# Reordered first transfers and inputs laid out in runs, in an eight-core decoder-layer kernel

## What was changed

- The x blocks, the memory and `w_in`, `w_xk`, `w_xv` are laid out in DRAM by block or column group, so that each transfer reads one run in every partition.
- At the start, x block 1 and 2 are issued when x block 0 has landed, the K weights when the V weights have landed, and the Q weights when the K weights have. The B, C and X weights are issued one block earlier each.
- In a context block the sum, reciprocal root and normalisation of the next block stand after the first two V tiles and no longer after all (three).
- The attention's score banks are taken from the banks that the last three convolution groups don't use; the output sums take the others.
- The exponential of the small table `xtab` stands before attention batch 8 and no longer before batch 0.
- Some buffers after the first move by 64 bytes.

```diff
-    w_in_d = din_w("w_in", [1024, 3072])
+    w_in_d = din("w_in", [6 * 128, 8 * 512])
...
         if kind == "c":
-            return [("sq", j + 1)] + vs + [("st", j + 1), ("ln", j + 1), ("h", j + 1)] + ks
+            return [("sq", j + 1)] + vs[0:2] + [("st", j + 1), ("ln", j + 1), ("h", j + 1)] + vs[2:] + ks
...
+    S_BANK = [b for b in range(8) if b // 2 not in {bank_no[NB - 1, what, 3] // 2 for what in "BCX"}][0:4]
+    O_BANK = [b for b in range(8) if b not in S_BANK]
...
             for h in range(2):
-                take(2 * (n % 2) + h)
+                take(S_BANK[2 * (n % 2) + h])
...
-            b0 = 4 + 2 * (bt["grp"] % 2)
+            b0 = O_BANK[2 * (bt["grp"] % 2)]
...
-        act.wait_ge(d_xtab, 16)
-        a.activation(out=xtab, in_=xtab, func=AF.Exp).then_inc(s_T, 1)
...
+                if n == 8:
+                    act.wait_ge(d_xtab, 16)
+                    a.activation(out=xtab, in_=xtab, func=AF.Exp).then_inc(s_T, 1)
...
         def load_w(k):
-            c0 = 512 * W_COL[k]
-            g.dma_start(out=w_in3[k], in_=w_in_d[:, :, c0:c0 + 512]).then_inc(d_win[k], 16)
+            r0 = 128 * W_COL[k]
+            g.dma_start(out=w_in3[k], in_=w_in_d[r0:r0 + 128, :].rearrange("p (a b) -> p a b", a=8)).then_inc(d_win[k], 16)
...
         load_w(G_V)
+        pool.wait_ge(d_win[G_V], 16)
         load_w(G_K)
         h_of(0)
+        pool.wait_ge(d_win[G_K], 16)
+        load_w(G_Q)
         for j in range(NB):
             for what, k in orders[j]:
                 if what == "h":
                     h_of(k)
-                    if k in (2, 3, 4, 5):
-                        load_w((G_Q, G_B, G_C, G_X)[k - 2])
+                    if k in (2, 3, 4):
+                        load_w((G_B, G_C, G_X)[k - 2])
...
-            src = memT if k == "m" else xT[:, :, BL[k][2]:BL[k][2] + BL[k][3]]
-            sy.dma_start(out=v3(out, 8), in_=src).then_inc(d, 16)
+            c0 = 0 if k == "m" else 8 * sum(BL[j][3] for j in range(k))
+            src = memb if k == "m" else xb[:, c0:c0 + 8 * BL[k][3]]
+            sy.dma_start(out=out, in_=src).then_inc(d, 16)
...
         load_x(0)
         sy.dma_start(out=vecs, in_=vecs_d[:, :]).then_inc(d_vecs, 16)
+        sp.wait_ge(d_x[0], 16)
         load_x(1)
         load_x(2)
```

More of the change, by code:

```diff
@@ L54, in build_program @@
     xT = din("xT", [1024, 4096]).rearrange("(c p) t -> p c t", p=128)
-    memT = din("memT", [1024, 256]).rearrange("(c p) t -> p c t", p=128)
+    xb = din("xb", [128, 8 * sum(n for _, n in CTX + OWN)])
+    memb = din("memb", [128, 8 * 256])
     tbh = din("tbh", [128, 24 * 256])
@@ L61, in din_w @@
         return din(name, shape).rearrange("(kc p) n -> p kc n", p=128)
-    w_in_d = din_w("w_in", [1024, 3072])
+    w_in_d = din("w_in", [6 * 128, 8 * 512])
     w_out_d = din_w("w_out", [1024, 1024])
     w_xqT_d = din_w("w_xqT", [1024, 1024])
-    w_xk_d = din_w("w_xk", [1024, 1024])
-    w_xv_d = din_w("w_xv", [1024, 1024])
+    w_xk_d = din("w_xk", [4 * 128, 8 * 256])
+    w_xv_d = din("w_xv", [4 * 128, 8 * 256])
     w_xo_d = din_w("w_xo", [1024, 1024])
@@ L103, in build_program @@
     hN = [sb(f"hN{i}", (160000, 167424)[i], 8 * MAXN, BF16) for i in range(2)]
[L104 to L110, removed]
+    vst = [sb(f"vst{i}", off, 512, BF16) for i, off in enumerate((166336, 173760, 174784, 199360, 200384, 201408, 202432, 203456))]
+    c_sb = sb("c_sb", 175872, MAXN)
+    ub = v3(sb("ub", 177472, 4 * 400), 4)
+    t1 = sb("t1", 183872, MAXN)
+    rstd1 = sb("rstd1", 185472, MAXN)
+    wm3 = [v3(sb(f"wm{i}", 187072 + 4096 * i, 8 * 256, BF16), 8) for i in range(2)]
+    memn = sb("memn", 195264, 8 * 256, BF16)
     memn3 = v3(memn, 8)
@@ L505, in qk @@
                         rows = slice(64 * h, 64 * h + 64)
-                        m = t.matmul(bank(2 * (n % 2) + h, u["n"], 256 * ui + u["col"]),
+                        m = t.matmul(bank(S_BANK[2 * (n % 2) + h], u["n"], 256 * ui + u["col"]),
                                      lhsT=kT3[rows, bt["hp"], cols(k0, u["d"], 128)],
@@ L510, in qk @@
             for h in range(2):
-                free[2 * (n % 2) + h] = (s_e, n + 1)
+                free[S_BANK[2 * (n % 2) + h]] = (s_e, n + 1)
         def out_cols(bt, o, u):
@@ L813, in _ @@
                     act.wait_ge(s_pg1, N_PG)
-                b0 = 2 * (n % 2)
+                b0 = S_BANK[2 * (n % 2)]
+                if n == 8:
+                    act.wait_ge(d_xtab, 16)
+                    a.activation(out=xtab, in_=xtab, func=AF.Exp).then_inc(s_T, 1)
                 if bt["kind"] == "x":
@@ L1046, in gather @@
             dve.wait_ge(s_av, batches.index(bt) + 1)
-            b0 = 4 + 2 * (gr % 2)
+            b0 = O_BANK[2 * (gr % 2)]
             src = v3(psall[:, b0 * 512:b0 * 512 + 1024], 2)
@@ L1225, in load_w @@
         def load_w(k):
-            c0 = 512 * W_COL[k]
-            g.dma_start(out=w_in3[k], in_=w_in_d[:, :, c0:c0 + 512]).then_inc(d_win[k], 16)
+            r0 = 128 * W_COL[k]
+            g.dma_start(out=w_in3[k], in_=w_in_d[r0:r0 + 128, :].rearrange("p (a b) -> p a b", a=8)).then_inc(d_win[k], 16)
         def load_m(k):
             src = w_xk_d if k < 4 else w_xv_d
-            g.dma_start(out=wm3[k % 2], in_=src[:, :, 256 * (k % 4):256 * (k % 4 + 1)]).then_inc(d_wm[k % 2], 16)
+            r0 = 128 * (k % 4)
+            g.dma_start(out=wm3[k % 2], in_=src[r0:r0 + 128, :].rearrange("p (a b) -> p a b", a=8)).then_inc(d_wm[k % 2], 16)
         def h_of(k):
@@ L1429, in make_in_maps, with by_group @@
     tbh, xtb = _bias_tables(rel_bias)
-    shared = dict(tbh=tbh, xtb=xtb, w_in=f(w_in)[0], w_out=f(w_out)[0], w_xqT=f(w_xq)[0].T, w_xk=f(w_xk)[0],
-                  w_xv=f(w_xv)[0], w_xo=f(w_xo)[0],
+    def by_group(w, n):
+        return w.reshape(8, 128, -1, n).transpose(2, 1, 0, 3).reshape(-1, 8 * n)
+    shared = dict(tbh=tbh, xtb=xtb, w_in=by_group(f(w_in)[0], 512), w_out=f(w_out)[0], w_xqT=f(w_xq)[0].T,
+                  w_xk=by_group(f(w_xk)[0], 256), w_xv=by_group(f(w_xv)[0], 256), w_xo=f(w_xo)[0],
                   w_up=f(w_up)[0].reshape(8, 128, 2, 22, 128).transpose(3, 1, 2, 0, 4).reshape(22 * 128, 2048),
@@ L1444, in make_in_maps @@
         m = dict(shared)
-        m.update(xT=xTl, memT=np.ascontiguousarray(mem[b].T), vecs=v)
+        x3 = xTl.reshape(8, 128, 4096).transpose(1, 0, 2)
+        xb = np.concatenate([x3[:, :, t:t + n].reshape(128, 8 * n) for t, n in CTX + OWN], axis=1)
+        memb = mem[b].T.reshape(8, 128, 256).transpose(1, 0, 2).reshape(128, 8 * 256)
+        m.update(xT=xTl, xb=np.ascontiguousarray(xb), memb=np.ascontiguousarray(memb), vecs=v)
         in_maps.append(m)
```

## The computation

```python
def reference(x, mem, ...):                       # one layer
    x = x + hybrid_mixer(rms_norm(x, g_mix), ...)  # dilated attention + gated conv
    x = x + memory_cross_attention(rms_norm(x, g_xattn), rms_norm(mem, g_mem), ...)
    x = x + conv_ffn(rms_norm(x, g_ffn), ...)
    return rms_norm(x, g_final)

def hybrid_mixer(h, ...):
    proj = h @ w_in                                # (b, s, 1024) @ (1024, 3072)
    q, k, v, gate_b, gate_c, x_in = split(proj)    # six groups of 512 columns
    attn = merge(dilated_window_attention(q, k, v, rel_bias, w, d)
                 for w, d in ((128, 1), (512, 4), (2048, 16)))
    conv = gate_b * causal_dwconv(gate_c * x_in, w_short_conv)
    return concatenate([rms_norm(attn, g_a), rms_norm(conv, g_c)]) @ w_out
```

## Where the time went without the edit

| what | value |
|---|---|
| time, median of 3 runs | 1192.21 us (1189.64 to 1193.2) |
| profiled execution: its time, its span | 1193.06 us, 1191.5 us |
| spans of the eight cores | 1172.3 to 1191.5 us |
| TensorE busy over the span | 1072.6 us (90%) |
| TensorE busy from 0 to 31 us, 31 to 54, 54 to 116, 116 to 306 | 1.99, 19.58, 47.64, 189.06 us |
| share of DMA engines busy in the same stretches | 0.89, 0.47, 0.89, 0.45 |
| bytes moved per time in the same stretches | 173, 143, 177, 104 GB/s |
| issue to landing, median: `w_xk` part, 512 KB, runs of 1 KB in DRAM | 6.4 us |
| issue to landing, median: `w_up` part, 512 KB, runs of 8 KB in DRAM | 5.1 us |
| x block of 1,536 KB, issue to landing, median | 11.7 us |
| `xtb` of 20 KB, issue to landing | 6.9 us |

### One profiled run, no edit

The page is one execution under the profiler, slowest core; times in us unless marked ns, Lnnn a source line. Parts: engine busy times, 40 slices in busy tenths (PEclk is TensorE's granted clock), DMA queues, the critical chain, the costliest instruction groups (busy, mean ns, idle before and its releaser), DMA issues.

```text
span 1191.5 us, 21414 instructions; the slowest of 8 cores (1172.3 to 1191.5 us)
## 1 busy us (share of the span) xinstructions
PE 1072.6 (90%) x7732; PEld 617.8 (52%) x7744; DVE 690.7 (58%) x1146; ACT 558.0 (47%) x843; POOL 227.6 (19%) x217
## 2 busy tenths in 40 slices
PE   0786999999788887989999999999999999799996
PEld 0443566668566653545555554444444444455553
DVE  1443434443688886664465777777777777312233
ACT  1433333333688876444565365555555555112111
POOL 1332221110032220000000023333333333200000
PEclk9998999999889977999999999999999999899999
DMA  8498742315400049702000003222222210901113
GB/s 169 129 196 182 192 85 55 61 28 138 164 3 2 2 82 212 202 1 54 1 1 1 1 1 54 36 36 36 37 36 36 37 31 9 176 17 58 57 57 113
DMA packets 52454, 83.10 MB, mean 70 GB/s; under 512 B 2176, under 2 KB 44288, under 8 KB 51968
## 3 DMA queue, kind: packets, MB, share of 16 engines
q0 software_dynamic: 22288, 35.68, 19.0%
q1 hardware_dynamic: 30064, 46.06, 12.5%
HBM read 104.82 MB, written 12.58 MB: 99 GB/s over the span
## 4 chain that ended last, share of the span: by engine, by line
PE 57%; ACT 14%; issue 10%; DVE 9%; POOL 5%; DMA 5%; ACTq 0%; DVEq 0%; POOLq 0%; SPq 0%
PE psall L424 38%; PE psall L700 13%; POOL act L1307 5%; PE psall L545 3%; ACT tv L946 3%; ACT tg L946 3%; DVE tv L1197 3%; PE psall L506 3%; DMA w_in<-w_in 2%; ACT e_sb L819 2%; DVE tg L1193 2%; ACT tg L934 2%; DMA xs<-xT 2%; DVE hN L982 1%; ACT acc L800 1%
## 5 line engine op out<-in xcount | busy, mean ns | idle before, releaser
L424 PE MATMUL psall<-hf,wup 128*128 128x412 bf16 (+1 forms) x1760 | 323.5, 336 | 12.4 <-DVE tg L1197 2.7
L424 PEld LDWEIGHTS psall<-hf,wup 128*128 128x128 bf16 x1760 | 164.2, 97 | 171.4 <-issue 49.0
L1307 POOL TENSOR_TENSOR act<-tg,tv 128x410 bf16<-128x410 f32 (+1 forms) x110 | 116.0, 1054 | 347.9 <-ACT tg L934 347.8
L424 PE MATMUL psall<-hN,w_in 128*128 128x384 bf16 (+3 forms) x1152 | 170.8, 309 | 2.4 <-DMA w_in<-w_in 2.4
L700 PE MATMUL psall<-act,wdn 128*128 128x410 bf16 (+1 forms) x880 | 160.6, 338 | 6.3 <-DVE tg L1197 6.3
L946 ACT ACTIVATE tg<-psall,vecs 128x410 f32<-128x410 f32 (+1 forms) x110 | 76.1, 692 | 151.0 <-POOL act L1307 144.7
L424 PEld LDWEIGHTS psall<-hN,w_in 128*128 128x128 bf16 x1152 | 112.9, 98 | 57.5 <-issue 3.2
L700 PEld LDWEIGHTS psall<-act,wdn 128*128 128x128 bf16 x880 | 86.0, 98 | 75.6 <-issue 8.3
L1193 DVE SCALAR_TENSOR_TENSOR tg<-psall,vecs,tg 128x410 f32<-128x410 f32 (+1 forms) x110 | 70.9, 645 | 79.7 <-ACT tg L946 79.7
L819 ACT ACTIVATE e_sb<-psall 128x1024 bf16<-128x1024 f32 x96 | 94.7, 1021 | 15.2 <-PE psall L506 13.9
L982 DVE SCALAR_TENSOR_TENSOR hN<-xs,vecs,rstd 128x384 bf16<-128x384 f32 (+2 forms) x72 | 51.2, 776 | 83.7 <-ACT rstd L719 83.7
(11 more groups left out here) (122 smaller groups left out, 1319.1 us busy)
## 6 DMA issues: line engine op xcount, KB each, us to landing
wup<-w_up POOLq DMA_DIRECT2D x22, 512.0 KB, 5.1
xs<-xT SPq DMA_DIRECT2D x7, 1536.0 KB, 11.7
yT<-xres SPq DMA_DIRECT2D x16, 410.0 KB, 3.3
w_in<-w_in POOLq DMA_DIRECT2D x6, 1024.0 KB, 17.0
wdn<-w_down POOLq DMA_DIRECT2D x8, 704.0 KB, 13.9
xres<-xT SPq DMA_DIRECT2D x3, 1640.0 KB, 45.6
xs<-xT SPq DMA_DIRECT2D x4, 1024.0 KB, 10.9
V<-vscr SPq DMA_DIRECT2D x2, 2048.0 KB, 12.3
```

What stands on the lines that cost most here:

```text
L424: m = t.matmul(out, lhsT=lhsT, rhs=rhs, start=i == 0, stop=i == len(pairs) - 1)
L1307: g.tensor_tensor(out=act_of(j, q)[:, 0:n], in0=tg[i % 2][:, 0:n], in1=tv[i % 2][:, 0:n], op=ALU.mult).then_inc(s_ab, 1)
```

## Expected

The prediction took TensorE's waits, before 116 us and at the attention's start, as what the change acts on, with TensorE nearly always busy elsewhere. Its terms, 9 + 5.5 + 4 + 5 = 23.5 us, gave 1168.5 us, range 1158 to 1179.

## Timing with the edit

Change in run time: -1.5%.

The changed kernel takes 1173.4 us, against 1190.9 us for the kernel before in the same comparison: a ratio of 0.9852, 95% interval 0.9828 to 0.9876, so 17.5 us are gone. (Medians and ranges of executions leave out those in which the cores of one die ran at a lower granted clock.) The prediction was 1168.5 us, 1158 to 1179.

The account below looks back on a forecast made before the run.

Parts of the forecast that it names:

- start, to V of block 1: Kernel start: x block 1 and K weights land near 24 us, second block's V starts near 36 instead of 45.20 us; 9 us.
- waits for the normalised block: Context blocks: TensorE's four waits, 6.8 us in all, are covered by the third V tile's matmuls, about 1.7 us; 5.5 us.
- late x block: TensorE's 5.9 us wait for a square: earlier Q weights and longer runs (5.1 against 6.4 us for 512 KB) win 4 us.
- start of the attention: ScalarE's 6.47 us table wait goes, scores need no last-convolution bank; first weighting near 310.1 instead of 314.81 us; 5 us.
- behind it: Behind the attention's start TensorE is nearly always busy with the same work, so earlier gains should arrive whole at the end.
- may keep some of it: DMA engines, 0.89 busy from 54 to 116 us, are asked for more by the faster pace and may keep some gain.
- The strongest way to the other side: Landing waits add latency, context blocks become bound by transfers: 10 us lost against 5 won at the attention, 1197 us; slower 0.02.

## Looking back

### Why the prediction was right, and where it was not

**The direction and the size held; the reason given for the largest term did not.** 23.5 us were forecast and 17.5 us measured. The main cause is what happens before the own blocks, the second half of the input projection: they start 15.2 us earlier on the slowest core and 11.1 us earlier in the mean of the eight (98.6 instead of 109.7 us). The first loads land sooner with the new layout in DRAM, and TensorE no longer waits for the normalised block in three of the context blocks ahead of them. With the old layout put back alone, the own blocks start 5.7 us later in the mean and the kernel takes 1178.7 us; with the old place of the normalisation put back alone, 5.6 us later and 1179.0 us. The forecast's terms against the two profiled executions, us:

| term | forecast | slowest core | mean of the eight cores |
|---|---|---|---|
| start, to V of block 1 (the second context block) | 9 | 9.3 | 6.0 |
| waits for the normalised block, V of block 1 to V of block 5 | 5.5 | 2.8 | 3.9 |
| late x block, V of block 5 to the own blocks | 4 | 3.1 | 1.2 |
| start of the attention | 5 | 4.6 | 3.4 |
| behind it | 0 | -0.7 | -1.4 |
| sum | 23.5 | 19.1 | 13.1 |

**The start: 9 us forecast, credited to issuing the first transfers by need. The size was right, the cause was wrong.** The V matmuls of block 1 were expected near 36 us and started at 35.9 us on the slowest core, 9.3 us earlier than before. But the main cause is the layout in DRAM. With the layout alone they start at 36.4 us in the mean of the cores. With the order alone (the layout undone in the changed kernel, whose other two parts act only later) they start at 40.2 us. Before it was 42.9 us, and with both it is 36.9 us. Each figure is one execution, and executions of the same start gave 36.9 to 38.0 us. Layout alone wins 6.5 us there, order alone 2.7 us, and with the layout in place no gain from the order is seen. The prediction took it that the first transfers share a bandwidth and that the order in which they are issued decides when they land; it counted the longer runs only in the term of the late x block. The runs show that the landing of the first transfers hung on the layout: x block 0, 1 MB, landed at 6.3 to 8.2 us in long runs and at 10.1 to 15.5 us in runs of 1 KB, with the same few transfers in flight. Issued all at once, it landed at 6.3 to 8.5 us (the kernel before with the layout alone) and at 10.4 to 16.6 us (the kernel before), so the order did nothing for this block. Whether it is the length of the runs or their places in DRAM is not separated. Whole stretches show less of it. From 0 to 330 us the weights' queue took 26.3% of the engines' time before and 23.6% after, and x's queue 29.4% and 27.8%, for the same bytes. And a 512 KB part of the key weights of the memory (`w_xk`) took 6.4 and 7.4 us (medians) in the two kernels that read it in runs of 1 KB, and 5.9 to 6.8 us, 6.8 us in the changed kernel, in the six that read it in runs of 8 KB. The 5.1 against 6.4 us from which the forecast priced longer runs did not carry over.

The Trainium skill ("DMA: Bandwidth & Descriptors", Specifications) gives 512 B as the least transfer for line rate. All runs that the layout lengthened were of 1 KB and more before, so by this row alone it would have brought nothing; the measurement differs and decides.

**That the 36 us came out is in part luck.** The forecast had x block 0 and the V weights landed near 12 us, x block 1 and the K weights near 24 us, and 12 us from there to V of block 1. On the slowest core x block 0 landed at 6.6 us, the V weights at 17.6 us, x block 1 at 20.1 us and the K weights at 27.2 us; and from x block 1 to V of block 1 it took 15.8 us, because the sum over block 1 stands behind block 0's V matmuls on TensorE (27.63 us), and these started late.

**What the order brought was spent at once.** On the slowest core the V weights landed at 17.6 us instead of 30.9 us, with the layout's help; with the layout alone the first V matmul starts at 20 to 21 us, released by its weights. In the changed kernel it starts at 21.6 us (22.4 us in the mean, against 20.4 us with the layout alone), because GpSimd waits for these weights ahead of its share of block 0's normalisation. The prediction read the landing of the weights as the start of the matmul and did not follow GpSimd's program order through the inserted wait. With the old order put back alone the kernel takes 1176.2 us against 1173.4 us, but its ratio to the kernel before is 0.9840 against 0.9852, and its own blocks start at 99.9 us in the mean, as they do in another kernel that has the new order. So a gain from the order beside the layout is not shown.

**The four waits for the normalisation: 5.5 us forecast.** The mechanism was right. With the old place of the normalisation put back alone, the stretch from V of block 1 to V of block 5 takes 5.3 us more and the kernel 5.6 us more (1179.0 us), of which 1.1 us in the profiled execution stand before that stretch. But it is three waits and not four: block 0 has only two V tiles, so nothing covers the wait before block 1, which is 3.3 us now and was 1.0 us. Three tiles of 1.7 us are about 5.1 us. The middle blocks took 12.0 instead of 13.5 us from V to V. On the slowest core the stretch gained only 2.8 us, since two blocks lost time to other things: block 1 took 13.4 us because TensorE ran slowly after an idle stretch (below), and block 3 took 12.7 us because an x block came late.

**The late x block: 4 us forecast.** On the slowest core the stretch from block 5's V to the own blocks went from 19.3 to 16.1 us, 3.1 us less, and TensorE's wait in it from 5.9 to 2.4 us. Without a late x the stretch takes 12.0 us before and 12.4 us after (the shortest of the eight cores). The faster pace asked for the x of the first own block sooner, and it came 14.4 us after its issue. In the mean of the cores only 1.2 us were won here, since only two of the eight cores had so late a block before (stretches of 19.3 and 20.1 us, the others 12.0 to 14.5); the term was read from the slowest core alone. The clause that the transfers "may keep some of it" was right. These 0.9 us and the 2.7 us above, less the 0.3 us more at the start, are the shortfall before the own blocks: 18.5 us forecast, 15.2 us measured.

**The attention start: 5 us forecast.** By the two slowest cores it was 4.6 us, by the mean of all 3.4 us. With the exponential and the banks put back alone the kernel takes 1182.0 us, 8.6 us more, 5.9 us of it in its own stretch in the mean. The exponential of a 20 KB table no longer holds back the first batch. The term was rightly read from the wait of 6.47 us and from the end of the convolution behind it, which bounds the gain. How much of it is the table's and how much the banks' is open.

**The rest.** 0.7 us were lost behind the attention's start (1.4 us in the mean). The remaining difference is in the comparison: the slowest core of the profiled executions gained 19.1 us, the medians differ by 17.5 us, and the prediction counted from 1192.2 us where the comparison has 1190.9 us.

**Whether the parts add, the totals don't show.** Put back one at a time, layout, order, normalisation and attention start cost 5.3, 2.8, 5.6 and 8.6 us, 22.3 us for a change of 17.5 us. But these kernels were not measured beside the changed one, and by the ratios to the kernel before the same four costs sum to 7.9 us. One overlap is shown where it arises: order and layout bring the same start forward (2.7 and 6.5 us alone, 6.0 us together). The layout alone wins 4.7 us of the time, measured beside the kernel before, although its own blocks start 8.5 us earlier in the mean. The reason is seen in that one kernel, its cause not isolated: the cores arrive earlier and closer together and wait longer for the small table (8.2 against 5.8 us in the mean), until the wait itself is taken off the path.

The strongest way to the other side, waits for landings that make the context blocks bound by transfers, did not come: from V of block 1 to the own blocks it takes 61.7 us in the mean, and 66.8 us before. The wait that was put in shows (about 4 of TensorE's 11.1 us of idle time at the start), but V of block 1 starts earlier all the same.

### What to carry to other kernels

When a kernel waits at its start for several transfers, try the DRAM layout before the order: one run in every partition moved the second block by 6.5 us, the order alone by 2.7 us, and the two did not add. A wait for a landing, put into an engine's program to pace its issues, also holds back the compute that stands behind it in that program: 4 us here. Issuing from there only after the compute, or from an engine with nothing else to do, would avoid it; no run here tried either. When parts are undone one by one, look for kernels that share their code up to a landmark: their difference there is the noise against which the others are read. With the slowest of eight cores as the metric, look at all cores' landmarks: of 19 us on the slowest core 6 us were a narrower spread.

### What the runs showed of the hardware

TensorE's speed after a short idle stretch was not expected to matter at this scale. The windows of core 1 of the changed kernel (us, then busy time and instructions of each engine, granted TensorE clock, DMA share, GB/s) show it:

```profile
28.90:32.60 3.70, 3.68 (x34) 3.04 (x31) 1.94 (x1) 1.10 (x2) 3.20 (x3) 1.00 1.01 184
35.90:40.40 4.50, 4.47 (x14) 1.67 (x15) 0.99 (x3) 0.60 (x1) 2.23 (x2) 0.63 0.96 220
40.40:49.30 8.90, 8.90 (x52) 4.91 (x50) 5.20 (x7) 2.30 (x4) 2.36 (x2) 1.00 0.60 161
```

After 3.35 us of idle the granted clock is 0.63 over the next 4.5 us, part of it at the lower of its two levels (1.2 of 2.4 GHz), and the 16 V matmuls take 5.30 us. With the order undone the idle stretch, 3.64 us, falls before block 0's K matmuls, and these take 5.32 instead of 3.66 us at a granted clock of 0.62, while block 1's V takes 3.62 us. The price is paid there too: block 1 is normalised at 33.9 us, but its V has to wait for the slow K matmuls and starts at 36.2 us. In both kernels the matmuls behind such a stretch took 1.7 us longer, and a table of waits doesn't show it.

It is not so after every such stretch. Of the eight cores of the changed kernel, six ran V of block 1 slowly, after 2.3 to 3.9 us of idle; core 0, after 1.00 us, did not, and neither did core 2:

```profile
36.35 3.61 PE L429 MATMUL psall<-w_in,hN 128*128 128x512 bf16 x16 [3.26 <-DVE hN L987]
```

So the length of the idle stretch alone does not tell whether the clock falls. These rows don't show what else decides.

The landing of the same 1 MB at the start differs between cores of one execution by up to 6 us when x is in short runs (10.2 to 16.2 us, those of the weights long) and by up to 2.4 us when it is in long ones.
